# Encoder layer on 8 cores: output weights loaded in the second pass, bias tables after the scores, a new order of steps on every engine

### What does this kernel compute?

```python
hm = rms_norm(x, norm_mix_w)
proj = hm @ w_in                       # q, k, v, z, x, B, C, dt
att = neighbourhood_attention(q, k, v, rpb)          # 8 heads, window 8 x 16, learned bias
ssd = ssd_bidirectional(xbc, z, dt, ...)             # 8 heads, conv of 5 taps, chunks of 128, gate, norm
x = x + concatenate([att, ssd]) @ w_out
hf = rms_norm(x, norm_ffn_w)
qry = (hf @ w_query).reshape(t, 8, 2, 128)
s = einsum('thzk,hznk->thzn', qry, sub_keys)         # top 16 of each half, then top 16 of the sums
act = gelu(einsum('td,thkd->thk', hf, expert_u[idx])) * softmax(top_s)
x = x + einsum('thk,thkd->td', act, expert_v[idx])   # 8 heads x 16 experts of each token
y = rms_norm(x, norm_final_w)
```

### Which lines change?

Three things change besides the addresses of nearly all buffers. The half of the output weights that the state space heads use (`sample_out` 4 to 7) waits for the last attention keys and values of the first pass instead of for all groups, and is issued before the last five weight loads of pass two. Sample bias tables from the fourth on wait until the scores three units before are done. The order of steps is new on all engines; the largest moves are below (SyncE issues the loads, TensorE, VectorE and ScalarE are the compute engines, GpSimd issues the gathers).

```diff
@@ SyncE @@
                     sp.wait_ge(summed, min(group_of("k", 0, 1), group_of("v", 0, 1)))
+                    if n > NP + 2:
+                        sp.wait_ge(scored, n - 2)
                     sp.dma_start(bias_of(n), bias_s[i]).then_inc(bias_in[n - NP], 16)
...
             def sample_out(k):
-                sp.wait_ge(summed, NG)
+                sp.wait_ge(summed, NG if k < HALF_K else min(group_of("k", 0, 1), group_of("v", 0, 1)))
...
-            x_piece(0, 0)
+            x_piece(0, 4)
+            w_use(0)
             x_piece(0, 1)
-            w_use(0)
-            w_use(1)
-            load(taps[:], conv_w, consts_in)
-            load(drow[:], rows_bcast(d_row, SSD_W), drow_in)
             load(ncol[:], norm_col, norm_in)
             x_piece(0, 2)
+            w_use(1)
             x_piece(0, 3)
-            x_piece(0, 4)
+            x_piece(0, 0)
...
             w_use(34)
-            bias_table(3)
-            bias_table(2)
-            bias_table(8)
-            bias_table(9)
-            bias_table(4)
-            bias_table(5)
-            bias_table(7)
...
+            sample_out(6)
+            sample_out(4)
+            sample_out(7)
+            sample_out(5)
             w_use(35)
...
@@ GpSimd @@
             up_rows(13)
+            down_rows(0)
+            down_rows(1)
+            down_rows(2)
+            down_rows(3)
+            down_rows(4)
             up_rows(14)
+            down_rows(5)
+            down_rows(6)
             up_rows(15)
+            down_rows(7)
...
@@ TensorE @@
-            project(30, 0)
-            project_out_prompt(0)
-            project_out_prompt(1)
-            add_partial(0)
...
             project(35, 0)
             project(36, 0)
             project(35, 1)
+            project_out_prompt(0)
+            project_out_prompt(1)
+            add_partial(0)
+            project(36, 1)
+            add_partial(1)
+            turn_rest("x", 1, 0)
+            project(38, 0)
+            turn_h_prompt()
...
+            queries_prompt(0)
+            project(37, 0)
+            query_sums(0)
+            project(37, 1)
+            queries_prompt(1)
+            project(38, 1)
+            query_sums(1)
+            project(39, 0)
+            prompt_score(0)
...
+            project(46, 1)
             turn(2)
...
             spread_prompt(0)
+            project_out_early(1)
+            spread_prompt(1)
...
             turn_h(0)
             turn_h(1)
-            spread_prompt(7)
             query(0)
             query(1)
             peer_score(NP)
+            spread_prompt(4)
+            spread_prompt(5)
+            spread_prompt(6)
+            spread_prompt(7)
             query(2)
...
@@ VectorE @@
+            x_add("s", 0)
+            x_add("s", 1)
+            h_variance("s")
+            prompt_dot(29)
+            h_scale("s")
+            first_half(NP)
+            prompt_dot(30)
+            prompt_dot(31)
+            prompt_weights(1)
             prompt_add(4, 0)
...
             prompt_add(6, 1)
-            h_variance("s")
-            h_scale("s")
             prompt_add(7, 0)
             prompt_add(7, 1)
-            first_half(NP)
             second_half(NP)
```

More of the change, by code:

```diff
@@ L511, in sample_query @@
                 sp.dma_start(wq[b][:], w_query[b]).then_inc(wq_in[b // 2], 16)
-            x_piece(0, 0)
+            x_piece(0, 4)
+            w_use(0)
             x_piece(0, 1)
-            w_use(0)
-            w_use(1)
-            load(taps[:], conv_w, consts_in)
-            load(drow[:], rows_bcast(d_row, SSD_W), drow_in)
             load(ncol[:], norm_col, norm_in)
             x_piece(0, 2)
+            w_use(1)
             x_piece(0, 3)
-            x_piece(0, 4)
-            load(dbias[:], dt_bias, dt_in)
[L524 to L529, removed]
-            load(mp[:], mask_p, mask_p_in)
[L531 to L537, removed]
+            x_piece(0, 0)
+            load(cm[:], consts, cm_in)
+            load(stack[:], pick_of, stack_in)
+            load(taps[:], conv_w, consts_in)
+            w_use(2)
+            w_use(3)
+            load(cbias[:], conv_b, consts_in)
+            load(dbias[:], dt_bias, dt_in)
+            load(alog[:], a_log, dt_in)
+            load(dirw[:], direction, dt_in)
+            load(mp[:], mask_p, mask_p_in)
             w_use(4)
             w_use(5)
+            load(drow[:], rows_bcast(d_row, SSD_W), drow_in)
             w_use(6)
+            x_piece(1, 0)
             w_use(7)
+            x_piece(1, 1)
             w_use(8)
-            x_piece(1, 0)
-            x_piece(1, 1)
+            x_piece(1, 2)
+            x_piece(1, 3)
             w_use(9)
-            x_piece(1, 2)
             w_use(10)
-            x_piece(1, 3)
             w_use(11)
@@ L552, in _ @@
             w_use(14)
+            x_piece(2, 0)
+            x_piece(2, 1)
             w_use(15)
+            x_piece(2, 2)
             w_use(16)
-            x_piece(2, 0)
+            x_piece(2, 3)
+            bias_table(0)
+            load(nrow[:], rows_bcast(ssd_norm, SSD_W), nrow_in)
             w_use(17)
-            x_piece(2, 1)
-            x_piece(2, 2)
             w_use(18)
-            x_piece(2, 3)
             w_use(19)
@@ L569, in _ @@
             w_use(27)
+            streamed(2)
             streamed(1)
+            streamed(0)
+            load(btw[:], between, btw_in)
+            streamed(3)
+            w_use(28)
+            load(ms[:], mask_s, mask_s_in)
+            w_use(29)
+            w_use(30)
             prompt_out(0)
             prompt_out(4)
+            w_use(31)
+            prompt_out(1)
+            prompt_load(wrow_ffn["p"][:], rows_bcast(norm_ffn, D), ffn_in["p"])
             prompt_load(xo["p"][:], x_own[:, 1], own_in["p"])
-            streamed(0)
-            streamed(2)
-            streamed(3)
-            w_use(28)
-            prompt_load(wrow_ffn["p"][:], rows_bcast(norm_ffn, D), ffn_in["p"])
-            prompt_out(1)
             prompt_out(5)
-            w_use(29)
             prompt_out(2)
@@ L616, in _ @@
             w_use(39)
-            sample_query(0)
-            sample_load(xo["s"][:], x_own[:, 0], own_in["s"])
-            sample_out(5)
-            sample_load(wrow_ffn["s"][:], rows_bcast(norm_ffn, D), ffn_in["s"])
-            sample_out(3)
-            sample_out(0)
-            sample_out(7)
-            sample_out(6)
-            sample_out(2)
-            sample_out(4)
+            bias_table(2)
+            bias_table(3)
+            bias_table(4)
+            sample_out(0)
+            sample_out(3)
+            bias_table(5)
+            sample_load(wrow_ffn["s"][:], rows_bcast(norm_ffn, D), ffn_in["s"])
+            sample_load(xo["s"][:], x_own[:, 0], own_in["s"])
+            sample_out(1)
+            sample_out(2)
+            bias_table(6)
+            sample_query(0)
+            bias_table(7)
             sample_query(1)
-            sample_out(1)
-            sample_query(6)
+            bias_table(8)
+            bias_table(9)
             sample_query(4)
             sample_query(2)
-            sample_query(7)
+            sample_query(6)
             sample_query(5)
             sample_query(3)
+            sample_query(7)
+            sample_query(10)
+            sample_query(12)
+            sample_query(14)
             sample_query(8)
-            sample_query(10)
-            sample_query(14)
-            sample_query(12)
+            sample_query(11)
+            sample_query(13)
+            sample_query(15)
             sample_query(9)
-            sample_query(11)
-            sample_query(15)
-            sample_query(13)
             sp.wait_ge(p_scored, 3)
@@ L802, in _ @@
             down_rows(15)
+            up_rows(25)
+            up_rows(26)
+            up_rows(27)
             up_rows(28)
-            up_rows(29)
-            up_rows(30)
-            up_rows(31)
             down_rows(16)
@@ L813, in _ @@
             down_rows(22)
+            up_rows(30)
+            up_rows(31)
             down_rows(23)
@@ L1344, in _ @@
             project(15, 0)
-            turn_rstd(1)
+            y_diag("p")
             project(15, 1)
             project(16, 0)
-            own_products()
             project(16, 1)
+            y_diag("s")
+            score(0)
             project(17, 0)
-            score(0)
+            project(18, 0)
             project(17, 1)
-            project(18, 0)
-            y_diag("p")
+            turn(0)
             project(18, 1)
+            spread_rstd(1)
+            project_own(19)
+            turn_v_first(1)
+            project_own(20)
+            turn_yn("p")
             turn_v_first(0)
-            project_own(19)
-            y_diag("s")
-            project_own(20)
             square_sums(2)
-            turn_v_first(1)
-            turn(0)
-            turn_yn("p")
+            weigh(0)
+            turn_rstd(1)
             project(21, 0)
```

(324 more changed lines are left out.)

433 lines of the change are left out of this document (157 added, 276 removed), and 44 rows, old and new, of the table T_TABLE.

### Where does the old version spend its time?

How to read it: one execution, slowest core, us unless ns; L and a number is a source line. 1 busy time by engine, 2 the same in 40 slices (tenths; PEclk the granted TensorE clock), 3 DMA queues, 4 the chain that set the end, 5 groups by cost and what they waited for, 6 DMA issues and landing times.

```text
span 850.9 us, 9390 instructions; the slowest of 8 cores (825.3 to 850.9 us)
## 1 busy us (share of the span) xinstructions
PE 659.4 (77%) x2870; PEld 426.0 (50%) x2870; DVE 500.6 (59%) x1460; ACT 297.1 (35%) x696; POOL 265.9 (31%) x230
## 2 busy tenths in 40 slices
PE   3998999987979798849745758767777687677585
PEld 3887889844778676524412324333343343333232
DVE  4699772444999777702557355574745647455443
ACT  6676754144423334420321312323223222313223
POOL 3044220000324257303042333332443244243340
PEclk9999999988989899969978888988989889898889
DMA  8453723959658769799799999999999999999993
GB/s 220 159 175 113 193 96 110 299 163 282 218 169 230 275 211 356 223 309 337 247 291 334 324 316 332 332 330 332 320 330 321 329 339 323 337 312 334 338 361 141
DMA packets 48161, 228.82 MB, mean 269 GB/s; under 512 B 6352, under 2 KB 9680, under 8 KB 31600
## 3 DMA queue, kind: packets, MB, share of 16 engines
q0 software_dynamic: 27648, 167.78, 59.1%
q1 hardware_dynamic: 20464, 60.45, 23.0%
HBM read 227.56 MB, written 0.66 MB: 268 GB/s over the span
## 4 chain that ended last, share of the span: by engine, by line
PE 35%; DMA 32%; issue 10%; DVE 10%; POOL 6%; ACT 5%; SPq 1%; POOLq 0%; DVEq 0%; ACTq 0%
DMA rows<-in_experts,idx 19%; PE acc L842 12%; PE tr L1285 12%; DMA vrows<-in_experts,idx_p 6%; POOL rows L711 4%; DVE junk L2460 2%; DMA wo_p<-in_w_out 2%; DMA wraw<-in_w_in 2%; DMA stream<-in_w_query 2%; POOL vrows L699 1%; ACT a L1818 1%; PE sc L842 1%; DVE cjunk L2360 1%; DVE h_lo L2104 1%; DMA xraw<-in_xT 1%
## 5 line engine op out<-in xcount | busy, mean ns | idle before, releaser
L1285 PE MATMUL tr<-rows,diag 128*128 128x512 f32 x512 | 271.8, 691 | 120.6 <-ACT diag L1824 120.6
L2460 DVE SCALAR_TENSOR_TENSOR junk<-rows,hf_s 128x1024 f32<-128x1024 f32 x128 | 155.6, 1225 | 169.8 <-DMA rows<-in_experts,idx 169.5
L1285 PEld LDWEIGHTS tr<-rows,diag 128*128 128x128 f32 x512 | 110.3, 222 | 270.7 <-ACT diag L1824 138.0
L711 POOL DMA_INDIRECT rows<-in_experts,idx x128 | 150.8, 1178 | 276.7 <-PE tr L1285 196.8
L842 PE MATMUL acc<-h_hi,w_hi 128*128 128x462 f32 (+1 forms) x272 | 106.5, 392 | 20.0 <-DVE h_lo L2104 13.7
L842 PE MATMUL acc<-h_lo,w_hi 128*128 128x462 f32 (+1 forms) x272 | 101.9, 375 | 0.0
L842 PE MATMUL acc<-h_hi,w_lo 128*128 128x462 f32 (+1 forms) x256 | 96.1, 375 | 0.0
L689 POOL DMA_INDIRECT urows<-in_experts,idx_p x32 | 39.1, 1222 | 119.6 <-DVE idx_p L2367 69.1
L842 PEld LDWEIGHTS acc<-h_hi,w_hi 128*128 128x128 f32 x272 | 53.0, 195 | 29.2 <-DVE h_lo L2104 13.7
L1815 ACT ACTIVATE a<-dots 128x4 f32<-128x4 f32 (+2 forms) x38 | 7.7, 203 | 142.4 <-DVEq L2463 142.4
L842 PEld LDWEIGHTS acc<-h_lo,w_hi 128*128 128x128 f32 x272 | 53.4, 196 | 4.0
(11 more groups left out here) (324 smaller groups left out, 862.0 us busy)
## 6 DMA issues: line engine op xcount, KB each, us to landing
wraw<-in_w_in SPq DMA_DIRECT2D x40, 512.0 KB
stream<-in_w_query SPq DMA_DIRECT2D x16, 512.0 KB, 9.7
wq<-in_w_query SPq DMA_DIRECT2D x16, 512.0 KB, 8.5
wo_p<-in_w_out SPq DMA_DIRECT2D x8, 512.0 KB, 15.5
wo<-in_w_out SPq DMA_DIRECT2D x8, 512.0 KB, 26.0
xraw<-in_xT SPq DMA_DIRECT2D x8, 462.0 KB, 5.8
bias<-in_bias_s SPq DMA_DIRECT2D x8, 288.0 KB, 6.7
rows<-in_experts,idx POOLq DMA_INDIRECT x128, 11.3
```

The lines of the kernel that those rows point to most:

```text
L711: pool.indirect_dma_start(out=rows[p % RING][:], out_offset=None, in_=experts, in_offset=bass.IndirectOffsetOnAxis(ap=idx[:, n, j:j + 1], ...
L1285: mm = pe.matmul(st_y[:, h * 512:(h + 1) * 512], diag[:, p % RING], rows[p % RING][:, D + h * 512:D + (h + 1) * 512], start=(p == 0), stop ...
L2460: own.add(dve.scalar_tensor_tensor(junk[:, p % 2], rows[p % RING][:, 0:D], 1.0, hf["s"][:], ALU.mult, ALU.mult, accum_out=dots[:, n, j:j + ...
```

### What were the times without the change?

| | before |
|---|---|
| median of 3 runs | 849.75 us |
| lowest, highest | 849.74, 857.97 us |
| profiled execution, its own time | 852.62 us |
| span of its slowest core | 850.9 us |
| spans of the 8 cores | 825.3 to 850.9 us |
| granted clock of the cores | 0.899 to 0.918 |

### What was expected?

It took the transfer of expert rows by the DMA engines as the late bound; later prompt gathers +15, bias tables +4, output weights -6 and free DMA time -9 summed to +4 us: 854 us, between 832 and 874 in 8 cases of 10.

### What happened to the run time?

New time over old: 1.019, so slower.

| | before | after |
|---|---|---|
| median | 850.37 us (4 runs) | 866.96 us (4 runs, 860.94 to 888.71) |
| ratio, with 95% interval | | 1.019 (1.0141 to 1.024) |
| profiled execution, its own time | 852.62 us | 870.54 us |
| span of its slowest core (core 2 in both) | 850.9 us | 868.8 us |
| spans of the 8 cores | 825.3 to 850.9 us | 846.5 to 868.8 us |

What follows compares the result with a forecast made beforehand.

Steps and rivals of the forecast that it cites:

- the expected loss of 4 us: Whole kernel: the terms +15 +4 -6 -9 gave +4 us, so 854 us.
- the sum: Whole kernel: +15 prompt gathers, +4 bias tables, -6 output weights, -9 free DMA time in 350:450, together +4 us.
- the DMA engines set the end: From the first sample gather on: DMA engines 99 to 100% busy at about 330 GB/s, moving expert rows.
- a tail that the change doesn't touch: After the first sample gathers (424.66 us): the remaining time stays the same, with 128 gathers needing over 400 us.
- the other side: Passes one and two: second pass ends some 15 us earlier, sample gathers start near 405 us, giving about 832 us.
- The later prompt branch: Prompt gathers: start some 30 us later behind twelve half groups, moving 4.9 MB later, a loss of 15 us.
- the bias tables that wait for scores: Sample bias tables: waiting for scores puts another 1.5 MB late, a loss of 4 us.
- The queries ahead of the last prompt rows: Sample's queries: no longer behind the last prompt rows, winning only the DMA engines' free time in 350:450, 9 us.
- the first four sample gathers: Start of the sample gathers: four can go early, the fifth still waits for the last prompt rows, which share its memory.
- The output weights: Before pass two ends: four tiles (2.1 MB) are loaded early, a gain of 6 us.

### Why was the prediction right in direction, and which step missed?

Predicted were 854 us (832 to 874) with slower as likely as within 1%; measured were 866.96 us against 850.37. The range holds the time, but the expected loss of 4 us was a quarter of the real one, and the sum had no term for the largest part of it. That the time fell into the range owes as much to the width of the range as to the account. "Cores at full clock" means below: the mean span of all cores with a granted clock of at least 0.89 in their run, against the same of the kernel before on the same chip.

**What held: the DMA engines set the end.** The prediction said that once the sample gathers run, the transfers are full, and so only bytes moved earlier count. After the change the engines of core 2 are 0.97 to 0.99 busy at 319 to 343 GB/s in the stretches of 50 us from 450 to 800 us; before it they were 0.97 to 1.00 busy at 326 to 330 GB/s. The eight cores had moved 6.9 MB less by 200 us and 3.5 MB less by 440 us, and the spans grew by 16.2 us on average. By the Trainium skill, page "DMA: Bandwidth & Descriptors", section "Specifications", one core's share of its memory is about 358 GB/s; the 330 GB/s of both kernels lie 8% below that, which agrees with engines that have little left to give.

But the prediction also took the end for the moment of the first sample gather plus a tail that the change doesn't touch. That failed: on the six cores whose clock was not low in the first pass, the first sample gather came 3.4 us later on average (414.2 to 417.6 us), and these cores ended 15.1 us later (836.5 to 851.6 us). The fifth sample gather is the better mark: it came 11.9 us later (419.4 to 431.2 us), as it stood 6 to 11 us behind the fourth instead of right behind it.

**What missed: the first pass had no term in the sum.** The prediction began its account at the prompt's branch, and named the first pass only on the other side, where its new order of loads was to help the second pass end some 15 us earlier and give 832 us. The first pass ended 7.2 us later (at 167.4 instead of 160.25 us), and this is the main cause: the kernel before with nothing but the new first pass took 1.0193 (1.0122 to 1.0264) of its time, the full change 1.019 (1.0141 to 1.024) on another chip. On cores at full clock the first pass alone cost 13.5 us, of 20.5 us for the change with its output weights loaded late, as before. The traces give it a smaller share: by 440 us the engines had moved 2.2 MB less with the new first pass alone and 3.5 MB less with the full change, by 800 us 2.2 and 5.1 MB. Three parts of it were timed alone, each in the kernel before:

- the fold of a small table moved to the head of GpSimd's order: 1.0117, +8.6 us on cores at full clock. GpSimd then stood until 18.7 us instead of starting its square sums at 5.5 us, ScalarE's two buffers of squares stayed full, and the split of the input waited with them. The Trainium skill, page "TensorE: Matmul & The Clock Gate", section "Step-by-step: what each phase is for", says that TensorE is the only engine that reorders; by that, a step at the head of another engine's order holds all behind it, and this trace agrees;
- the new order of loads, with the first piece of x (the input) last of eight: 1.0077, +8.7 us on cores at full clock. The first square sum came at 14.9 us;
- the new order of compute steps of that pass: +7.3 us on cores at full clock, no verdict on the slowest core.

Each of the three alone ends the first pass about as late as all three together. Medians of the eight cores of one execution each, us:

| | TensorE's wait for the split input | first pass ends |
|---|---|---|
| before | 13.7 | 160.25 |
| fold moved to the head | 20.7 | 167.0 |
| new order of loads | 19.5 | 165.8 |
| new order of compute steps | 15.3 | 165.95 |
| all three | 17.1 | 166.8 |
| full change | 17.7 | 167.4 |
| full change, first loads, ScalarE's start and fold put back | 12.9 | 163.25 |

The fold and the loads are two locks on the same door: both hold the start of TensorE's work. (That all three parts together hold it less than either of these two alone is not explained by a run.) That is why putting back only the loads and ScalarE's start in the changed kernel moved nothing in the trace (the first pass ended at 167.95 us), while putting back the fold as well brought it to 163.25 us. The new order of compute steps is another matter: of its 5.7 us only 1.6 are lost at the start. In the middle of the pass TensorE stands idle 3.1 us longer (7.3 against 4.2 us in 25:175 us, mean of the eight cores), and what a lower granted clock takes there, (1 minus the clock) times the length, summed over stretches of 25 us, is 5.6 us against 2.0; against this, one half group fewer stands ahead of the end. That the order itself lowered the clock isn't shown, since the two were traced on different chips.

**The later prompt branch was sized too small in time, and still costs less than the first pass.** Predicted: the first prompt gather 30 us later, as 12 half groups of 2.52 us stand ahead of it, and 15 us of transfers with it. Measured: about 40 us later on cores at full clock (207 to 217 us before, 251 to 254 us after). Three more half groups, moved in between the branch's own steps, and the later first pass had not been counted. Part of this was paid back in the tail, see below: all that is new behind the first pass adds 7 us to the cores at full clock (845.1 us with the new first pass alone, 852.1 us for the change with its output weights loaded late), and nothing that can be seen to the slowest core (1.0193 against 1.0194, each give or take 0.7 to 0.8 points). For what it covered, then, the prediction's +4 us was near. Its term of 4 us for the bias tables that wait for scores was tested by no run.

**The queries ahead of the last prompt rows: a gain, as the sum had it.** The prediction had 9 us for all free time of the engines in 350:450 us. With the old order put back alone the changed kernel went from 1.019 to 1.0362 of the time before, some 14 us, but with low clocks in 3 of its 4 runs; on cores at full clock of one chip it was 5 us (857.3 against 852.1 us), and by 440 us 3.1 MB fewer had been moved, 9 us at 330 GB/s. So the sign is shown and the size is not. It said that the first four sample gathers could go early and that the fifth waits for the last prompt rows. The fifth does (455.30 us on core 2), but the first doesn't go early: it was issued at 441.10 us, 1.3 us after the last down gather, since GpSimd's order still has all down gathers ahead of it. The last eight of those waited 36.62 us for `spread_prompt(4)` (27.27 us on core 0), which waits for the last up rows to be multiplied.

**The output weights: not seen, and not refuted.** The prediction gave the early load 6 us. With the late load put back alone the ratio was 1.0194 (1.0113 to 1.0275), against 1.019 (1.0141 to 1.024) on another chip: no gain is seen, but the intervals are too wide to exclude 6 us. By 440 us its engines had moved 2.0 MB less than those of the change, which fits the four tiles (2.1 MB).

**Open.** Why 7 us of a first pass become 13.5 us of the span wasn't settled: in the two traced executions, on different chips, the spans of the eight cores differ by 7.2 us on average (838.0 and 845.3 us) and the bytes at 440 us by 2.2 MB, 7 us at 330 GB/s; the 13.5 us are from many runs on one chip. Nor was the opposite kernel, the change with the old first pass, run. That the old first pass would make the changed kernel as fast as before is not shown; the 7 us behind the first pass speak against it on cores at full clock.

### What carries over to other kernels?

If a transfer queue is the bound from some moment on, add up the bytes moved by that moment, over all cores, before and after; the stretch where the account parts is where to look, even if it lies hundreds of microseconds ahead of the wait that the chain shows. In an order of steps read the head of every engine first: a cheap step that needs a late load can cost far more than its own length (a step of 0.20 us cost 8.6 us here). A delay with several causes may not show by undoing one of them; add each alone to the old kernel as well. And compare a point inside the stretch as well as its end: causes that end it equally late can lose their time in different places.

### What did the runs show of the hardware?

Two neighbouring cores could fall to a lower granted clock together, with the other two of their die untouched. In the profiled run of after, cores 2 and 3 had 0.81 in 50:200 us and the others 0.95 to 0.99. Core 2 in stretches of 25 us (the same columns as above):

```profile
75.00:100.00 25.00, 24.55 (x151) 22.02 (x151) 19.84 (x43) 21.59 (x38) 7.74 (x6) 0.81 0.67 188
100.00:125.00 25.00, 24.64 (x138) 23.38 (x136) 18.48 (x26) 12.01 (x23) 11.95 (x7) 0.81 0.34 98
```

The clock was 1.00 in 0:50 us, with TensorE busy in 32.30 of 50 us, and 0.87 in 50:75 us, with TensorE busy in 23.25 of 25 us. Such cores issue their first prompt gather 15 us later (267 against 252 us) and decide the time of that run. A core below 0.875 over the whole span occurred in 14 of 22 runs of the kernels with the new second part, and in 18 of 67 of those with the old one; the chip matters too, as the kernel before alone had 1 of 7, 5 of 19 and 5 of 11 on its three chips. Why an order of steps behind 170 us should matter for a clock that falls before 75 us, no run here explains.
